# Order of two VectorE steps in the attention stage of a fused two-block kernel: the half-sum of a finished head before the low part of the transposed probabilities

## What was changed

In VectorE's loop over the steps, `add_halves` (every eighth step, s = 13, 21, 29, 37, 45 and 53) now stands ahead of `turned_lo(s - 4)` instead of behind it. Nothing else differs; at s = 53 there is no `turned_lo` any more, as its 48 steps end at s = 51.

```diff
                     if 0 <= s - 1 < len(NSTEP):
                         normalise(s - 1)
-                    if 0 <= s - 4 < len(NSTEP):
-                        turned_lo(s - 4)
                     if s >= 6 and (s - 6) % 8 == 7:
                         h = (s - 6) // 8
                         r = slice(64 * (h % 2), 64 * (h % 2) + 64)
                         dve.wait_ge(sem("n_out_act"), h + 1)
                         add_halves(r, bank[7], br[r, h // 2, :], sem("n_sum"), root, sq_sum)
+                    if 0 <= s - 4 < len(NSTEP):
+                        turned_lo(s - 4)
                     if s == 3:
```

## What the kernel has to compute

```python
s_c = jnp.einsum("bqgrd,bngd->bqgrn", qb, k_cmp) * scale          # compressed keys
p_c, _, _ = _masked_softmax(s_c, m_c)
o_c = jnp.einsum("bqgrn,bngd->bqgrd", p_c.astype(qb.dtype), v_cmp)
...
p_s, _, _ = _masked_softmax(s_s, m_s)                             # selected blocks
o_s = jnp.einsum("bqgrk,bqgkd->bqgrd", p_s.astype(qb.dtype), v_sel)
...
p_w, _, _ = _masked_softmax(s_w, m_w)                             # window
o_w = jnp.einsum("bqgrk,bkgd->bqgrd", p_w.astype(qb.dtype), vw)
return gb[..., 0:1] * o_c + gb[..., 1:2] * o_s + gb[..., 2:3] * o_w
...
y_b = _nsa(...) * jax.nn.silu(n_z)
```

## The kernel as it stood

| | |
|---|---|
| time, median of 3 runs | 1368.64 us (1367.75 to 1369.1) |
| profiled execution: time, span | 1367.75 us, 1366.0 us |
| TensorE busy | 1316.9 us, 96% of the span |
| VectorE busy | 772.5 us, 57% |
| ScalarE busy | 525.7 us, 38% |
| chain that ended last, by engine | PE 86%, DVE 8%, ACT 3%, issue 2%, DMA 1% |

### One profiled run, no edit

One profiled execution on the slowest core, in us unless ns is written; L12 is line 12 of the kernel. 1 busy time (PEld: TensorE's weight loads), 2 busy tenths in 40 slices (PEclk: granted clock), 3 DMA queues, 4 the chain that ended last, 5 costly groups with the idle time before them and its releaser, 6 DMA issues.

```text
span 1366.0 us, 16147 instructions
## 1 busy us (share of the span) xinstructions
PE 1316.9 (96%) x6129; PEld 1083.8 (79%) x6129; DVE 772.5 (57%) x1067; ACT 525.7 (38%) x744; POOL 29.1 (2%) x31
## 2 busy tenths in 40 slices
PE   7899999999999899999999999999999899977997
PEld 6688888888888777788888888888887788866876
DVE  5745444444447675655454444445685588876454
ACT  5433222323333555432232223334233445655334
POOL 6000000000000000000000000000000000020000
PEclk9999999999999999999999999999999999979998
DMA  5222323222332101222223222235342120103311
GB/s 184 93 93 92 113 86 108 77 85 88 101 110 62 57 32 63 93 93 92 92 92 104 87 89 86 84 104 165 98 154 72 52 62 17 63 0 113 119 62 62
DMA packets 120887, 119.41 MB, mean 87 GB/s; under 512 B 13500, under 2 KB 117896, under 8 KB 120584
## 3 DMA queue, kind: packets, MB, share of 16 engines
q1 hardware_dynamic: 120784, 118.76, 27.4%
q10 hardware_dynamic: 56, 0.01, 0.0%
HBM read 114.57 MB, written 4.19 MB: 87 GB/s over the span
## 4 chain that ended last, share of the span: by engine, by line
PE 86%; DVE 8%; ACT 3%; issue 2%; DMA 1%; SPq 0%; DVEq 0%; ACTq 0%
PE psum L1731 25%; PE psum L1733 25%; PE psum L1732 25%; DVE w_lo L1090 1%; PE psum L1934 1%; PE psum L2094 1%; PE psum L1911 1%; PE psum L2066 1%; PE psum L2080 1%; ACT w_hi L640 1%; PE psum L1771 1%; PE psum L2152 1%; DMA band<-in_c_band 1%; PE psum L1921 1%; DVE du L1408 0%
## 5 line engine op out<-in xcount | busy, mean ns | idle before, releaser
L1731 PE MATMUL psum<-xg_hi,w_hi 128*128 128x512 f32 x1072 | 426.1, 397 | 3.2 <-DVE xg_lo L1645 2.2
L1733 PE MATMUL psum<-xg_hi,w_lo 128*128 128x512 f32 x1072 | 417.7, 390 | 0.0
L1732 PE MATMUL psum<-xg_lo,w_hi 128*128 128x512 f32 x1072 | 417.5, 389 | 0.0
L1731 PEld LDWEIGHTS psum<-xg_hi,w_hi 128*128 128x128 f32 x1072 | 201.6, 188 | 47.0 <-DVE xg_lo L1645 3.5
L1733 PEld LDWEIGHTS psum<-xg_hi,w_lo 128*128 128x128 f32 x1072 | 201.2, 188 | 42.7
L1732 PEld LDWEIGHTS psum<-xg_lo,w_hi 128*128 128x128 f32 x1072 | 201.5, 188 | 40.0 <-issue 1.2
L1207 DVE TENSOR_TENSOR w_lo<-w_raw,w_hi 128x2048 fp32r<-128x2048 f32 x42 | 96.3, 2293 | 151.3 <-ACT w_hi L719 151.3
L1231 DVE TENSOR_TENSOR w_lo<-w_raw,w_hi 128x2048 fp32r<-128x2048 f32 x32 | 73.4, 2292 | 115.9 <-ACT w_hi L738 115.9
L1731 PE MATMUL psum<-act_hi,w_hi 128*128 128x512 f32 x352 | 137.2, 390 | 0.0
L1732 PE MATMUL psum<-act_lo,w_hi 128*128 128x512 f32 x352 | 137.0, 389 | 0.0
L1733 PE MATMUL psum<-act_hi,w_lo 128*128 128x512 f32 x352 | 136.9, 389 | 0.0
(11 more groups left out here) (360 smaller groups left out, 1673.7 us busy)
## 6 DMA issues: line engine op xcount, KB each, us to landing
w_raw<-in_ffn_w_gate SPq DMA_DIRECT2D x22, 1024.0 KB, 5.2
w_raw<-in_ffn_w_up SPq DMA_DIRECT2D x22, 1024.0 KB, 5.2
w_raw<-in_w_in SPq DMA_DIRECT2D x16, 1024.0 KB, 5.4
w_raw<-in_ffn_w_down SPq DMA_DIRECT2D x16, 768.0 KB, 4.1
w_raw<-in_ffn_w_down SPq DMA_DIRECT2D x16, 640.0 KB, 3.9
w_raw<-in_mla_w_o SPq DMA_DIRECT2D x4, 1024.0 KB, 4.8
w_raw<-in_w_out SPq DMA_DIRECT2D x4, 1024.0 KB, 5.0
w_raw<-in_w_ple_gate SPq DMA_DIRECT2D x4, 1024.0 KB, 5.0
```

The lines of the kernel that those rows point to most:

```text
L1731: pe.matmul(o, wh, xh, start=start, stop=False, skip_group_check=True)
L1732: pe.matmul(o, wh, xl, start=False, stop=False, skip_group_check=True)
L1733: return pe.matmul(o, wl, xh, start=False, stop=stop, skip_group_check=True)
```

## A guess before measuring

The prediction took TensorE to set the end in the sparse attention; 5.3 us at four steps plus 0.6 us at step 45 gave 5.9 us, so 1374.5 us, range 1372.6 to 1376.0 us, slower with chance 0.91.

## Measured

Change in run time: +0.55%.

The changed kernel takes 1375.52 us (median of 5 runs, 1375.03 to 1377.87) against 1368.64 us (median of 5 runs, 1367.52 to 1369.10). The ratio is 1.0055 with a 95% interval of 1.0042 to 1.0069, so about 7.5 us more (5.7 to 9.4). The profiled execution took 1375.42 us with a span of 1373.6 us, 7.6 us more than before. The work is the same: TensorE is busy 1317.0 us (1316.9 before), VectorE 772.4 us (772.5).

The account below looks back on a forecast made before the run.

Parts of the forecast that it names:

- No slack in the wait at the transposition: TensorE, step 13: the transposition waits for exactly the delayed `pn_lo`, which ends at 1108.96; the transposition starts at 1109.11.
- a delay of 1.32 us: VectorE, step 13: the two `add_halves` instructions ahead move `pn_lo`'s end to 1110.28, the transposition to about 1110.43.
- The work behind a waiting transposition: TensorE runs in order, so all behind the transposition, a projection quarter first, stands still for 1.32 us.
- The earlier end of the gate multiplication: `n_sum` comes about half a microsecond earlier, but the product starts only at 1110.73, so nothing there waits for it.
- The strongest rival: Weight load's 0.36 us idle is `n_sum`'s wait, gained five times, stall made up later: 1366.8 us; within 0.2% 0.06, faster 0.03.
- Four steps on TensorE's path: Steps 13, 21, 29 and 37: TensorE is the chain, so each loses 1.32 us, 5.3 us in all.
- Half of the fifth step hidden: Step 45: the chain already runs through VectorE's `sq_sum`, so TensorE's stall is partly hidden; half is taken, 0.6 us.
- The sum: Whole kernel: the loss at the first four steps plus that at step 45, 5.9 us, so 1374.5 us.

## Looking back

### Why the prediction had the direction right and the size too small

The main cause is the one that the prediction named. In the sparse attention TensorE runs in order and had no slack at one transposition in each of the first five heads. That transposition may overwrite its bank only when VectorE has taken the low part of the probabilities from it. With VectorE's two instructions for a finished head (the sum of its halves and the gate multiplication) put ahead, the low part comes later, and TensorE stands 1.28, 1.54, 1.28, 1.54 and 1.28 us, 6.9 us in all. With TensorE's independent projection quarter moved ahead of that transposition, and VectorE's order left as changed, the kernel took 1368.51 us, ratio 0.9995 (0.9981 to 1.0009) to the kernel before. The same move without the change gave a ratio of 1.0001 (0.9992 to 1.0011). So the loss is TensorE's standing and not VectorE's order. The trace of the kernel with the quarter moved keeps about 0.25 us in each of two heads, where the quarter (1.38 us) is shorter than the wait.

Point by point:

- No slack in the wait at the transposition, and a delay of 1.32 us, the time that the two instructions hold VectorE at step 13: right. The distance from VectorE's row maximum to TensorE's transposition grew from 1.82 to 3.13 us, by 1.31 us. With the sum alone ahead of the low part TensorE stood 0.56 us there (0.81 us in the odd heads), and the kernel took 1371.81 us.
- The work behind a waiting transposition stands too, though it is independent: right; the projection's first product starts 0.06 us after the transposition. The Trainium skill, page "PSUM — Partial Sum Buffer", section "Engine vs sequencer instructions", says that TensorE's matmuls start and complete in program order; the trace agrees, by those 0.06 us.
- The earlier end of the gate multiplication (`n_sum`), for which TensorE's first product of the next head waits, is worth nothing: right. The 0.36 us of idle time ahead of that product's weight load is there unchanged. The strongest rival, that this was the wait and would go, falls.
- Four steps on TensorE's path at 1.32 us each, 5.3 us: a little too small. From the row maximum of step 13 to that of step 45 the trace grew by 5.60 us. The prediction took the length of step 13 for all, but in the heads with odd numbers (steps 21 and 37) the two instructions hold VectorE longer and TensorE stands 1.54 us. The mechanism is in the last section.
- Half of the fifth step hidden, 0.6 us: this is the step that failed. The prediction saw the chain of the kernel before run through VectorE at step 45 and concluded that VectorE's work, whose length does not change, would cover part of TensorE's stall; no row stood behind the half. But that chain goes on through ScalarE, and TensorE's own way to the same end was only 0.15 us shorter. VectorE waits for TensorE's scores of step 47, and it waited there before as well (0.20 us): the two were in step. With the order changed at step 45 alone, the idle time there became 1.51 us, and the stretch from step 45 to the dilated attention grew by 1.15 us, in one execution; in the changed kernel it grew by 1.16 us. Only about 0.15 us was hidden, the time that VectorE had been waiting for ScalarE ahead of `k_st`, the low part of the dilated attention's keys.
- The sum: 5.60 + 1.16 = 6.76 us by the trace, against 5.9 us forecast. The time forecast was 1374.5 us, with 1376.0 us as the upper end; the median is 1375.52 us, but the ratio of 1.0055 puts the changed kernel at 1376.2 us, with an interval of 1374.4 to 1378.1 us. The upper end left too little room: in the traces of the six kernels, with nothing changed ahead of it, the row maximum of step 13 starts anywhere from 1107.29 to 1110.21 us. The 0.7 us between 6.76 and 7.5 us is inside the interval of the ratio (5.7 to 9.4 us); its cause is not shown.

### What to carry to other kernels

Two VectorE instructions that are both ready are not equal: the one that frees a buffer of the engine that sets the end goes first, and the one whose consumer comes later can wait (here 1.6 us later: the transposition at 1109.11, the weight load of the product at 1110.73 in the kernel before). Where the order can't be had, independent work of the waiting engine put ahead of its wait can fill it, as the projection quarter did here up to its own length of 1.38 us. And a chain that passes to another engine does not mean that a stall of the first is covered: look for the next place where the second waits for the first, and at how long it waited there already.

### What the runs showed of the hardware

The same two VectorE instructions cost TensorE 1.28 us in even heads and 1.54 us in odd ones. The sum is read from partitions 0 to 63 and written to partitions 0 to 63 in even heads, to 64 to 127 in odd ones. Timeline of the changed kernel at step 21, an odd head:

```profile
1130.28 0.55 DVE L1563 TENSOR_SCALAR pm<-pm,row_inv,rstd 128x512 f32<-128x512 f32 x1
1130.85 0.69 DVE L1534 TENSOR_TENSOR sq_sum<-psum,root 64x512 f32<-64x512 f32 x1
...
1131.57 0.69 DVE L1537 TENSOR_TENSOR br<-br,sq_sum 64x512 f32<-64x512 f32 x1
1132.29 0.56 DVE L1569 TENSOR_TENSOR pn_lo<-psum,pn_hi 128x384 fp32r<-128x384 f32 x1
...
1133.00 0.30 PE L2080 MATMUL psum<-ident,pm 128*128 128x128 f32 x1 [1.54 <-DVE pn_lo L1569]
```

Each instruction starts 0.02 to 0.03 us after the end of the one ahead of it (1130.28 + 0.55 = 1130.83, then 1130.85). At step 13, an even head, the sum starts 0.46 us after a normalisation of the same length began (1109.03 to 1109.49), and `pn_lo` starts 0.61 us after a multiplication of 0.68 us began (1110.20 to 1110.81): they overlap. The Trainium skill, page "VectorE: DVE Perf Modes", section "Two Vector instructions with no wait between them", says that an instruction whose output or input starts in another group of 32 partitions than the last one in the same memory is held until all earlier ones have finished. The trace agrees: the sum and the `pn_lo` behind the multiplication each start 0.11 us later in the odd head (0.57 instead of 0.46 us and 0.72 instead of 0.61 us after the start of the one ahead). That is 0.22 of the 0.26 us.

In the even head the multiplication, which waits for the sum's own semaphore, starts 0.71 us after the sum (1109.49 to 1110.20). In the kernel with the sum alone ahead, `pn_lo`, which has no such wait, follows the sum after 0.60 us (1111.03 to 1111.63). By these two rows a wait of VectorE on its own last result cost 0.11 us; no run changed that wait alone.
